# A decoder layer on eight cores: the w2 blocks of both FFNs loaded from GpSimd's queue instead of SyncE's

## The diff under test

Before, the w2 loads stood in SP's program between the other loads. Now GpSimd's program issues them, with the same buffers and the same waits. The first FFN's eleven stand after the `sinks` load, which waits for the sums of the first four `ada` pieces; the second FFN's first two stand after the second `power`, the others after the third. SP goes through the same order with the w2 entries left out.

```diff
@@ SyncE
-            def load_w2(v):
-                if v == BLOCKS:
-                    sp.wait_ge(pv_done, 2)
-                elif v >= 2 and v != BLOCKS + 1:
-                    sp.wait_ge(*w2_used(v - 2))
-                sp.dma_start(w2_raw[v % 2][:, :, :], t["down"][v // BLOCKS, v % BLOCKS]).then_inc(w2_in[v % 2], 16)
-
             sp.dma_start(c_one, t["c"]).then_inc(c_in, 16)
-            for kind, x in ORDER:
-                if kind == "w2":
-                    load_w2(x)
-                    continue
+            for kind, x in STREAM:
                 load(PLACE[kind, x])
@@ GpSimd
             pool.wait_ge(ada_sum, EARLY * GROUPS)
             rows(sinks[:, 0:NH], "sinks", sinks_in)
 
+            def load_w2(v):
+                if v == BLOCKS:
+                    pool.wait_ge(pv_done, 2)
+                elif v >= 2 and v != BLOCKS + 1:
+                    pool.wait_ge(*w2_used(v - 2))
+                pool.dma_start(w2_raw[v % 2][:, :, :], t["down"][v // BLOCKS, v % BLOCKS]).then_inc(w2_in[v % 2], 16)
+
+            for v in range(BLOCKS):
+                load_w2(v)
+
             def power(l):
                 pool.wait_ge(ln_var, l + 1)
                 pool.tensor_tensor(rstd, var_eps, half_pow, ALU.pow).then_inc(ln_rstd, 1)
...
             power(1)
+            load_w2(BLOCKS)
+            load_w2(BLOCKS + 1)
             power(2)
+            for v in range(BLOCKS + 2, 2 * BLOCKS):
+                load_w2(v)
 
             pool.wait_ge(*used(len(STREAM) - RAW))
```

## The program it belongs to

```python
def swiglu(u, w1, w3, w2):
    return (jax.nn.silu(u @ w1) * (u @ w3)) @ w2
...
mods = c_act @ w_ada + b_ada                      # 9 * 1024 values
u = modulate(h, sh1, sc1)
f = swiglu(u, ffn1_w1, ffn1_w3, ffn1_w2)
h = layer_norm(ALPHA * h + 0.5 * (1 + gt1) * f, ln1_g, ln1_b)
u = modulate(h, sh2, sc2)
z = u @ w_in + b_in
...
y = concatenate([attention(q, k, v, sinks), multiscale_pool(p)]) @ w_out + b_out
h = layer_norm(ALPHA * h + (1 + gt2) * y, ln2_g, ln2_b)
u = modulate(h, sh3, sc3)
f = swiglu(u, ffn2_w1, ffn2_w3, ffn2_w2)
h = layer_norm(ALPHA * h + 0.5 * (1 + gt3) * f, ln3_g, ln3_b)
```

## Baseline

| | before |
|---|---|
| time, median of 3 executions | 427.12 us (424.35 to 428.68) |
| span of the profiled execution, slowest core (core 6) | 422.4 us |
| spans of the eight cores | 412.8 to 422.4 us |
| busy PE / DVE / ACT / POOL | 359.2 / 323.4 / 206.2 / 6.6 us |
| moved by SP's queue (q1) | 118.33 MB, 85.4% of the DMA engines' time |
| moved by GpSimd's queue (q0) | 2.49 MB, 1.6% |
| w2 block, issue to landing, median of 22 | 8.7 us |
| w1/w3 block of 2 MB, issue to landing, median of 20 | 15.5 us |

### Profiler output for the unedited kernel

How to read it: one execution, slowest core, us unless ns; L and a number is a source line. 1 busy time by engine, 2 the same in 40 slices (tenths; PEclk the granted TensorE clock), 3 DMA queues, 4 the chain that set the end, 5 groups by cost and what they waited for, 6 DMA issues and landing times.

```text
span 422.4 us, 4345 instructions; the slowest of 8 cores (412.8 to 422.4 us)
## 1 busy us (share of the span) xinstructions
PE 359.2 (85%) x1556; PEld 278.9 (66%) x1556; DVE 323.4 (77%) x508; ACT 206.2 (49%) x328; POOL 6.6 (2%) x16
## 2 busy tenths in 40 slices
PE   3304879999997799999999897999969999999991
PEld 1303658888885678777877776783648887678860
DVE  2477855587985687779984996978698878789966
ACT  2004345434442454344442465348859767676740
POOL 0000000000000000000000010000000000010000
PEclk9999989999999699999999999999999999999997
DMA  6999997999999799999999997697799999987321
GB/s 154 356 272 255 364 311 280 305 291 319 302 304 346 254 318 323 350 334 358 286 323 364 309 304 251 248 307 242 225 331 337 360 329 322 348 258 278 111 88 50
DMA packets 16503, 121.10 MB, mean 287 GB/s; under 512 B 1697, under 2 KB 2721, under 8 KB 9058
## 3 DMA queue, kind: packets, MB, share of 16 engines
q1 hardware_dynamic: 15794, 118.33, 85.4%
q0 software_dynamic: 688, 2.49, 1.6%
HBM read 120.29 MB, written 0.52 MB: 286 GB/s over the span
## 4 chain that ended last, share of the span: by engine, by line
PE 48%; DMA 21%; issue 13%; SPq 7%; DVE 7%; ACT 3%; POOL 1%; POOLq 0%; DVEq 0%; ACTq 0%
DMA raw<-up 10%; DMA w_raw<-down 9%; PE ps L382 8%; PE ps L384 8%; PE ps L383 8%; SPq L312 6%; PE ps L421 5%; PE ps L423 5%; PE ps L422 5%; DMA w_pool<-w_pool 3%; PE ps L526 3%; DVE low L285 2%; DVE w_lo L834 1%; PE ps L408 1%; PE ps L534 1%
## 5 line engine op out<-in xcount | busy, mean ns | idle before, releaser
L382 PE MATMUL ps<-high,u_hi 128*128 128x512 f32 (+1 forms) x304 | 123.4, 406 | 20.5 <-DVE low L285 18.2
L285 DVE TENSOR_TENSOR low<-raw,high 128x1024 fp32r<-128x1024 f32 (+1 forms) x100 | 115.6, 1198 | 10.9 <-ACT high L623 10.8
L384 PE MATMUL ps<-high,u_lo 128*128 128x512 f32 (+1 forms) x304 | 118.6, 390 | 0.0
L383 PE MATMUL ps<-low,u_hi 128*128 128x512 f32 (+1 forms) x304 | 118.5, 390 | 0.0
L623 ACT ACTIVATE high<-raw 128x1024 fp32r<-128x1024 f32 (+1 forms) x100 | 98.1, 1033 | 11.8 <-DMA raw<-up 11.8
L856 DVE SCALAR_TENSOR_TENSOR piece<-piece,c_row 128x1024 f32<-128x1024 f32 x72 | 85.7, 1221 | 17.6 <-DMA piece<-ada 17.4
L382 PEld LDWEIGHTS ps<-high,u_hi 128*128 128x128 f32 x304 | 58.3, 192 | 34.7 <-DVE low L285 18.6
L630 ACT ACTIVATE w_hi<-w_raw 128x1024 fp32r<-128x1024 f32 x44 | 44.2, 1054 | 55.1 <-DMA w_raw<-down 55.1
L834 DVE TENSOR_TENSOR w_lo<-w_raw,w_hi 128x1024 fp32r<-128x1024 f32 x44 | 51.8, 1220 | 23.5 <-ACT w_hi L630 23.5
L384 PEld LDWEIGHTS ps<-high,u_lo 128*128 128x128 f32 x304 | 58.1, 191 | 12.6
L383 PEld LDWEIGHTS ps<-low,u_hi 128*128 128x128 f32 x304 | 58.3, 192 | 11.3 <-issue 0.5
(11 more groups left out here) (109 smaller groups left out, 211.5 us busy)
## 6 DMA issues: line engine op xcount, KB each, us to landing
raw<-up SPq DMA_DIRECT2D x20, 2048.0 KB, 15.5
piece<-ada SPq DMA_DIRECT2D x14, 2048.0 KB, 19.6
w_raw<-down SPq DMA_DIRECT2D x22, 1024.0 KB, 8.7
piece<-ada SPq DMA_DIRECT2D x16, 512.0 KB, 17.5
raw<-up SPq DMA_DIRECT2D x8, 512.0 KB, 21.7
raw<-w_in SPq DMA_DIRECT2D x2, 2048.0 KB, 18.9
raw<-w_out SPq DMA_DIRECT2D x2, 2048.0 KB, 13.0
h<-x_rows SPq DMA_DIRECT2D x2, 512.0 KB, 10.6
```

The lines of the kernel that those rows point to most:

```text
L285: eng.tensor_tensor(low[s][:, k, 0:n], raw[s][:, k, 0:n], high[w % HIGH][:, k, 0:n].bitcast(f32), ALU.subtract).then_inc(low_ok, 1)
L382: pe.matmul(out, x_h, high[hs][:, k, 0:n], start=(k == 0), stop=False)
L383: pe.matmul(out, x_h, low[ls][:, k, 0:n], start=False, stop=False)
L384: mm = pe.matmul(out, x_l, high[hs][:, k, 0:n], start=False, stop=(k == last))
```

## On the chip

Slower: a run takes 5.3% more time than it did.

The change makes the kernel slower: 449.75 us median (446.65 to 452.89, 4 executions) against 425.75 us for the kernel before (424.35 to 428.68, 4 executions), a ratio of 1.053 with a 95% interval of 1.044 to 1.062.

A forecast was written before the change was run, and what follows sets the result against it. The prediction took the matmul engine as busy over most of the span, losing time to waits for weights. 17 us from w2 landings, perhaps a few more from the 18.68 us load, less about 6, net about 11: 416 us, range 403 to 434.

The forecast's parts named there:

- the estimate of a w2 landing: Down product's weight loads: at 329 GB/s, half for w2, a 1 MB block was to land in 6.4 us.
- 17 us of gain: Chain of waits: three w2 landings were to shrink from 36.3 to 19.2 us together, 17 us less.
- less 6 for slower 2 MB loads: Waits for w1/w3: each w2 load slows the 2 MB loads where engines are full, taking back about 6 us.
- the chain's w2 landings: Chain of waits before the change: three w2 landings of 14.13, 12.54 and 9.62 us, forecast to fall to 19.2 us together.
- traffic stayed the same: DMA engines, 0.98 busy between 165 and 250 us: the change can't remove traffic, so little is won there.
- SP ran ahead: SP's queue: without w2 entries it was to issue loads ahead as far as its six buffers allow.
- the 18.68 us load: A w1/w3 load on the chain of waits: no longer held by the w2 wait before it, may give a few us.
- The 209.6 us: SP's queue: 18 waits for a free w2 buffer for the down product, which the change was to remove.
- The rival that came true: GpSimd's w2 loads land slowly beside a full SP queue, eight blocks some 2 us longer: 443 us; slower by over 1%, 0.23.

## Looking back

### Why the prediction was wrong

I forecast 416 us, about 11 us faster; the kernel became 24 us slower, 425.75 to 449.75 us.

**The main cause** is that w2 lost its place in line. In SP's one queue a w2 block went behind the loads already issued, but ahead of all later ones: one block landed after 7.5 us, the 2 MB load issued 0.37 us behind it after 14.2 us. On a queue of its own it shares the DMA engines with whatever SP has in flight: in one such wait its first packet moved only after 4.4 us, and from then on its 8 KB packets took turns one for one with SP's of 16 KB. So w2 moved 1.05 MB and SP's queue 4.00 MB. In the changed trace five blocks of the first FFN landed after 14 to 26 us, and four of these landings stand on the chain of waits. Three runs show it. When SP kept its old waits and only the w2 loads sat on the other queue, so that SP's next loads started beside each w2 block, ten of the first FFN's eleven blocks landed after 12 to 23 us and the kernel took 1.079 times the time of before. When w2's packets were halved, its share over a landing fell from 1 byte in 5 to 1 in 6.5 and a late block took 21.4 us. And when the first two blocks were put back and SP's packets were cut to a quarter, so that w2 got 1 byte in 3.4, the three late landings fell from about 15 to 10-12 us, the second FFN began where it had begun before (295.5 us, before 296.3) and the kernel took 433.7 us, in one execution, 10 us less than without the cut and 1 us more than the kernel before on that chip. Whether the cut brings something by itself was not tried on the kernel before. What holds up w2's first packet stays open; with SP's queue idle it moved after 1.2 us.

**The step that failed** is the estimate of a w2 landing: 329 GB/s, half of it for w2, so 6.4 us for 1 MB. The half was assumed. Over one late landing w2 got a fifth, 66 GB/s, and 1 MB took 15.86 us: 4.4 us without a packet, then 31% of the bytes. From that step the sum took 17 us of gain, less 6 for slower 2 MB loads; the chain's w2 landings grew from 36.3 to 87.6 us instead of falling to 19.2.

**A term left out**: the opening. The change puts the first w2 loads behind the sums of four conditioning pieces, so block 0 is issued at 49.84 instead of 33.80 us, beside a queue that holds five 2 MB loads by 54 us, and the down product starts at 70.3 instead of 63.7 us. With those two blocks alone put back the kernel took 444.4 us, the change on the same chip 454.5 us: about 10 us.

**What held**: traffic stayed the same; SP ran ahead, its 2 MB loads landed in 12.9 instead of 15.5 us, and the 18.68 us load left the chain. That gave nothing in the end, since w2 then set the pace. The 209.6 us for which SP's queue had stood waiting for a w2 buffer, and which I wanted to remove, had kept later loads behind w2.

**The rival that came true**: slower, since w2 lands late beside a queue that never pauses. I gave it 443 us, with landings of 12 us and eight blocks 2 us late each. It was fewer blocks and 5 to 7 us each. Part of that is TensorE's clock: behind one of these waits the granted clock was 0.58 and twelve matmuls of the down product took 0.43 us each instead of 0.23, about 2.5 us.

**How the loss divides**: about 10 us is the opening and about 9 us the later blocks up to the second FFN, both from runs; the second FFN's 10 us is read from the trace alone. There three blocks landed in about 12 us, and two steps between issues took 14.6 and 15.5 us instead of 8.5. No run isolated that part. With the first two blocks put back and SP's packets cut to a quarter little is left for it, 433.7 us against 432.5 before on that chip, but there the second FFN ran at a granted clock of 0.80 to 0.82 in steps mostly of 9.7 us instead of 8.5, which can hide such waits.

### What to carry to other kernels

A second queue is not a second path: it takes the same engines and gives up the order of the first. Before moving a load, ask which loads it was served ahead of, and price it by the share that another small load gets beside the full queue. The profile before had such loads: the three on GpSimd's queue behind the first FFN, 1.4 MB by their sizes, took 13.3 us from the first issue to the last landing, 109 GB/s, and not half of 329. The Trainium skill's page "Trainium Kernel Development and Optimization" says in "Key Constraints" that issuing from several engines only saves the sequencer's issue time; the traces agree, and here that time was 0.33 us for most w2 loads.

### What the runs showed that I had not expected

A load on a second queue waited twice. Beside a full SP queue its first packet moved about 4 us after the issue (3.7 to 5.6 us in the late landings of the first FFN that were looked at), whether SP's rows were 16 or 4 KB; with SP's queue idle after 1.2 us. From then on the turns went by packets, one each on every engine, so that the bytes went by the length of a row: with 16 KB rows on SP's queue and 8 KB rows on GpSimd's the whole landing came to 3.8 to 1 in bytes, with 4 KB rows on SP's to 2.5 to 1, with 4 KB rows on GpSimd's to 5.5 to 1. And a wait that looks like loss, SP standing still for w2's buffer with the w2 load next in line, did the work of a priority; the same wait with w2 on the other queue made the kernel slower still (1.079).
